# The second layer's feed-forward of a two-layer diffusion backbone, in two phases: gate and up first, then down as one seven-product multiplication

## Chip, cores and metric
One core of a Trainium2 chip. The metric is the device time of one execution in microseconds (us); smaller is better. The kernel before takes 3269.39 us (median of 3 runs, 3269.04 to 3269.75).

## What is computed
The reference is a two-layer backbone over 1024 latent and 256 context tokens of width 1024. Everything is float32. Each layer ends with a gated feed-forward; in the second layer (layer 1) it runs on the 1024 latent tokens only:

```
def swiglu(a, wg, wu, wd):
    return (jax.nn.silu(a @ wg) * (a @ wu)) @ wd
...
h = h + g2 * swiglu(modulate(rmsnorm(h, g), sh2, sc2), wg, wu, wd)
```

`wg` and `wu` are 1024 x 2816, `wd` is 2816 x 1024. Tiles of 128 make 22 hidden tiles, handled as 11 pairs.

## The kernel before, in words
Activations lie with features on the partitions and tokens along the row, so `[128, 8, 1024]` is a whole stream. A float32 product is made as three matmuls of rounded parts: weight-high x activation-high, weight-high x activation-low, weight-low x activation-high. So every weight block is split into a high part (a rounding copy) and a low part (block minus high), and so is every activation.

`mixer_ffn(..., "l1", ...)` (line 1588) holds the attention's output projection, the norm, and the feed-forward of layer 1. Each engine has its own program, and they meet only through semaphores. The first pair of hidden tiles is computed plainly (`column`, L2001). The other ten pairs run in the loop `each(pe, mid.iters)` (L2100), one pair per iteration:

- **Gate and up.** Each is a product of a 2x2 block matrix of weights (2 hidden tiles by 2 halves of the 1024 inputs) with a 2x2 block matrix of activations (2 halves of the inputs by 2 halves of the tokens). It is done with seven block products (`product`, L2042, 12 matmuls of 128x128 by 128x512 each) where eight would be the plain way. The sums of activation blocks are made once (`factors`, L2494; rounded by `factor_high` L2261 and `factor_low` L2504; `third_low` L1898). The sums of weight blocks are made on GpSimd for each pair (`combine`, L1851: 4 for the gate, 4 for the up).
- **Down.** For the pair before, in the plain way: `down_halves` (L2058) has two calls of 48 matmuls, with the gated pair as the other operand. VectorE adds each result to the residual stream at once (`use`, L2479; 16 additions of 128x512 per pair).

One iteration is 84 + 84 + 96 = 264 matmuls. Who does what besides: GpSimd makes all 18 weight halves of an iteration, each by a small settling instruction (L1841), a high part (L1847) and a low part (L1849), and the 8 weight sums (L1853). VectorE adds the seven products up into the four blocks of the gate and of the up (`add_product`, L2508, one operand in PSUM), multiplies the two (`gated_product`, L2541, both operands in SBUF) and makes the low part of the gated blocks (L2538). ScalarE copies each first product (L2267), applies silu (L2274) and makes the high part of the gated blocks (L2282). SyncE issues all weight loads (L1766, 512 KB each), six per iteration, each as soon as its slot is free. The order in which PE takes the products is written out by hand:

```
for x, P in enumerate((1, 2, 6, 7, 5, 4, 3)):
    if x == 6:
        pe.wait_ge(s["first"], i * 2 + 2)
    product(i, UP[x], 7 + x, P)
...
with each(pe, mid.iters) as i:
    gate_products(i)
    down_halves(i, 1, DOWN[2:])
    up_products(i)
for c in range(2):
    down_halves(mid.iters, c, (2 * c, 2 * c + 1))
```

So after the loop the last pair's down product is left: 96 matmuls, which can start only when the last gated blocks are split. Their additions and the output stores (L1800) follow each other to the end. Ahead of the loop, PE works off the four plain blocks while GpSimd and VectorE prepare the sums and the first weight halves.

## Time and profile before

| | |
|---|---|
| median of the runs | 3269.39 us |
| the profiled execution, span from first to last instruction | 3271.7 us |
| TensorE busy with matmuls | 3100.0 us (95%) |
| GpSimd, VectorE, ScalarE busy | 1887.5, 1864.1, 1003.9 us |
| mean granted TensorE clock | 0.979 |
| layer-1 feed-forward loop and its end | 2664 to 3271.7 us of the span |

The profiled execution gives no other time of its own than its span. PE is TensorE (matmul), PEld its weight load, DVE VectorE, ACT ScalarE, POOL GpSimd, SP SyncE. PEclk or "clock" is the granted clock of TensorE as a share of 2.4 GHz. A wait stands behind `<-` with the engine that ended it.

### The profile page before, as it was taken

How to read it: one execution, taken by the hardware profiler on the slowest of the kernel's cores; microseconds unless marked ns; L12 is line 12 of the kernel's file. 1: busy time of each engine (PE TensorE's matmuls, PEld its weight loads, DVE VectorE, ACT ScalarE, POOL GpSimd, SP SyncE). 2: the span in 40 equal slices, each digit the busy share in tenths (PEclk: the TensorE clock that was granted, in tenths of full speed). 3: DMA queues.
4: the chain of work that ended last, by engine and by line, in shares of the span. 5: the costliest groups of instructions: out<-in, count | busy, mean ns of one | idle time of the engine just before them, and what ended most of it. 6: DMA issues, size and time to landing. Idle time of an engine off the chain costs nothing. (4 is left out here: it accounts for less than half of the span.)

```text
span 3271.7 us, 43749 instructions
## 1 busy us (share of the span) xinstructions
PE 3100.0 (95%) x14814; PEld 2549.7 (78%) x14814; DVE 1864.1 (57%) x2502; ACT 1003.9 (31%) x1761; POOL 1887.5 (58%) x1700
## 2 busy tenths in 40 slices
PE   7998998999999999999898979999998999999999
PEld 6777876788888888888786757777776778888887
DVE  5585665555444444444535557777766765454454
ACT  4323675140000000000333447676672311010110
POOL 3584775652222222222433258888888688888884
PEclk9999998999999999999999989999999999999999
DMA  6367223322122121211122441111114111111112
GB/s 234 111 201 202 69 57 120 123 71 67 63 64 64 64 64 58 63 59 59 51 80 98 144 137 40 47 40 39 47 29 146 61 45 58 45 51 58 52 47 81
DMA packets 123537, 262.52 MB, mean 80 GB/s; under 512 B 35184, under 2 KB 66160, under 8 KB 123312
## 3 DMA queue, kind: packets, MB, share of 16 engines
q1 hardware_dynamic: 110256, 217.76, 21.2%
q10 hardware_dynamic: 13184, 43.52, 4.4%
q8 instruction: 54, 0.88, 0.1%
q14 instruction: 43, 0.35, 0.0%
HBM read 217.60 MB, written 43.58 MB: 80 GB/s over the span
## 5 line engine op out<-in xcount | busy, mean ns | idle before, releaser
L1546 POOL TENSOR_TENSOR a_pl<-a_p,a_ph 128x512 fp32r<-128x512 f32 x320 | 450.7, 1430 | 103.4 <-ACT a_p L1491 98.4
L2483 DVE SCALAR_TENSOR_TENSOR residual<-ps,mod,residual 128x512 f32<-128x512 f32 (+1 forms) x440 | 302.8, 696 | 312.0 <-PE ps L164 312.0
L128 POOL TENSOR_TENSOR small<-ident 128x1 f32<-128x1 f32 x108 | 41.6, 385 | 704.0 <-PE ps L164 407.3
L164 PE MATMUL ps<-mixed_hi,l_whi 128*128 128x512 f32 (+1 forms) x1200 | 426.4, 355 | 6.0 <-PE ps L164 4.0
L164 PE MATMUL ps<-mixed_lo,l_whi 128*128 128x512 f32 (+1 forms) x1200 | 425.5, 355 | 0.0
L164 PE MATMUL ps<-mixed_hi,l_wlo 128*128 128x512 f32 (+1 forms) x1200 | 425.2, 354 | 0.0
L164 PE MATMUL ps<-hidden,l_whi 128*128 128x512 f32 (+1 forms) x1056 | 284.2, 357 | 6.3 <-POOL l_wlo L139 5.1
L164 PE MATMUL ps<-a_q,a_k 97*128 97x512 f32 x960 | 273.2, 398 | 1.2 <-POOL a_q L1565 1.2
L164 PEld LDWEIGHTS ps<-mixed_hi,l_whi 128*128 128x128 f32 x1200 | 227.3, 189 | 40.0 <-issue 8.1
L164 PEld LDWEIGHTS ps<-mixed_lo,l_whi 128*128 128x128 f32 x1200 | 227.4, 189 | 31.5
L164 PEld LDWEIGHTS ps<-mixed_hi,l_wlo 128*128 128x128 f32 x1200 | 227.1, 189 | 31.7
L1490 ACT ACTIVATE a_ph<-ps 128x512 fp32r<-128x512 f32 x320 | 192.4, 601 | 179.9 <-PE ps L164 179.0
L139 POOL TENSOR_TENSOR l_wlo<-l_raw,l_whi 128x1024 fp32r<-128x1024 f32 x88 | 230.6, 2620 | 7.3
L164 PE MATMUL ps<-hidden,whi 128*128 128x512 f32 x704 | 221.0, 396 | 6.5 <-POOL wlo L1849 3.5
L1392 DVE TENSOR_REDUCE a_top<-ps 128x1 f32<-128x512 f32 x256 | 172.3, 687 | 95.6 <-PE ps L1316 95.6
L164 PEld LDWEIGHTS ps<-hidden,l_whi 128*128 128x128 f32 x1056 | 188.2, 190 | 35.4 <-POOL l_wlo L139 5.2
L2255 ACT ACTIVATE hidden<-gated 128x512 fp32r<-128x512 f32 (+1 forms) x70 | 39.5, 565 | 564.2 <-DVE gated L2472 564.1
L164 PEld LDWEIGHTS ps<-a_q,a_k 97*128 97x128 f32 x960 | 179.9, 191 | 38.3 <-issue 1.4
L1849 POOL TENSOR_TENSOR wlo<-raw,whi 128x512 fp32r<-128x512 f32 x144 | 187.2, 1300 | 12.0
L1491 ACT ACTIVATE a_p<-ps 128x512 f32<-128x512 f32 x320 | 193.2, 604 | 0.0
L164 PE MATMUL ps<-hidden,l_wlo 128*128 128x512 f32 (+1 forms) x528 | 187.7, 356 | 0.0
L2472 DVE TENSOR_TENSOR gated<-gated,ps 128x512 f32<-128x512 f32 (+1 forms) x70 | 42.1, 604 | 217.2 <-PE ps L164 208.4
(355 smaller groups left out, 7413.6 us busy)
## 6 DMA issues: line engine op xcount, KB each, us to landing
l_raw<-in_w_ffn SPq DMA_DIRECT2D x66, 512.0 KB, 3.6
raw<-in_w_ffn SPq DMA_DIRECT2D x66, 512.0 KB, 3.7
l_vraw<-in_mod_t ACTq DMA_DIRECT2D x48, 512.0 KB, 3.7
f_vraw<-in_mod_t ACTq DMA_DIRECT2D x24, 512.0 KB, 4.1
a_k<-scratch_k SPq DMA_DIRECT2D x32, 320.0 KB, 7.0
f_raw<-in_w_in SPq DMA_DIRECT2D x16, 512.0 KB, 5.2
l_raw<-in_w_out SPq DMA_DIRECT2D x16, 512.0 KB, 3.8
raw<-in_w_out SPq DMA_DIRECT2D x16, 512.0 KB, 4.5
```

The source lines that it names most:

```text
L128: e.nc.gpsimd.tensor_tensor(e.spare[:, 0:1], e.ident[:, 0:1], e.ident[:, 0:1], ALU.mult)
L139: nc.gpsimd.tensor_tensor(e.wlo[:, s, 0:n], e.raw[:, s, 0:n], e.whi[:, s, 0:n].bitcast(F32), ALU.subtract).then_inc(e.split_done, 1)
L164: last = nc.tensor.matmul(out, a, b, start=at == 0, stop=at == n - 1)
L1392: nc.vector.tensor_reduce(top[:, q:q + 1, c], e.ps[:, bank:bank + BANK], AX.X, ALU.max).then_inc(s["auxr"], 1)
L1490: nc.scalar.activation(ph[:, kk % 2, c], b, ACT.Exp).then_inc(s["exp"], 1)
L1491: nc.scalar.activation(p[:, kk % 2, c], b, ACT.Exp).then_inc(s["exp"], 1)
L1546: nc.gpsimd.tensor_tensor(pl[:, kk % 2, c], p[:, kk % 2, c], ph[:, kk % 2, c].bitcast(F32), ALU.subtract).then_inc(s["pl"], 1)
L1849: nc.gpsimd.tensor_tensor(wl[:, slot(pos), :], of, wh[:, slot(pos), :].bitcast(F32), ALU.subtract).then_inc(s["half"], 1)
L2255: nc.scalar.activation(hh[:, y, a:a + w], hm[:, a:a + w], ACT.Copy).then_inc(s["hi"], 1)
L2472: nc.vector.tensor_tensor(hm[:, a:a + w], sg[:, a:a + w], e.ps[:, 3 * BANK + a:3 * BANK + a + w], ALU.mult).then_inc(s["prod"], 1)
L2483: last = nc.vector.scalar_tensor_tensor(h[:, m, a:a + w], e.ps[:, o:o + w], e.mod[:, g, c:c + 1], h[:, m, a:a + w], ALU.mult, ALU.add)
```

## The change
`mixer_ffn1` takes the place of `mixer_ffn` for layer 1. Its first part (output projection, norm, first pair) issues the same matmuls. Then:

- **Phase one**, ten iterations: only the seven gate products and the seven up products of a pair (168 matmuls), through seven weight slots and seven PSUM banks. ScalarE makes the high parts of the 14 weight halves (`weight_high`), GpSimd the 14 low parts and the 8 sums, with no settling instruction. The gated blocks are kept unsplit. VectorE makes four sums of them (`hidden_factors`), and SyncE stores the seven blocks (1.84 MB, 14336 bytes per partition) to a DRAM scratch (`store_hidden`). In SyncE's program this store stands between the loads of the next gate weights and the loads of the next up weights.
- **Phase two**: the down product as a single 2x2 block product over the whole hidden size: seven products of 11 steps each, 12 matmuls per step (924 in all). For each step, one hidden block (256 KB) is loaded back from the scratch and split (high on ScalarE, low on VectorE), and one weight block of 128x512 is split (high on ScalarE, low on GpSimd). In products 3 to 6 of the order GpSimd also makes one weight sum per step for a later product. All down weights (44 loads of 256 KB) are brought into memory that the products have left. Each product is added into one to four blocks of the residual stream: 56 additions of 128x512, where there were 176.

Parts of the diff (lines that only say `...` stand for what is left out):

```diff
+GATE_ORDER = (1, 2, 7, 6, 5, 4, 3)
+DOWN_ORDER = (1, 2, 4, 7, 6, 5, 3)
+DOWN_INTO = {1: ((0, 0), (0, 1), (1, 0), (1, 1)), 2: ((0, 0),), 4: ((1, 0),), 7: ((1, 0), (1, 1)), 6: ((0, 1), (1, 0), (1, 1)),
+             5: ((0, 1), (1, 1)), 3: ((0, 1),)}
+DOWN_PLACE = {1: "11", 2: "12", 4: "22", 7: "11", 6: "11", 5: "21", 3: "12"}
+HIDDEN_SLOT = {(0, 0): 0, (1, 0): 1, (0, 1): 5, (1, 1): 6}
+T4, T3, T2, T1 = 2, 3, 4, 5
+DOWN_GROUPS = ((0, 1), (2, 3, 4), (5, 6, 7), (8, 9, 10))
+BRING, BRAW = 6, 8
...
+        DOWN = {"11": X1 + X3[0:3], "12": X3[3:8] + X4[0:6], "22": X4[6:8] + X5[4:8] + X6[0:5], "21": X6[5:8] + X7}
+        FREED = {"11": [1] * 8 + [3] * 3, "12": [3] * 5 + [4] * 6, "22": [4] * 2 + [5] * 4 + [6] * 5, "21": [6] * 3 + [7] * 8}
...
+                def store_hidden(pair):
+
+                    sp.wait_ge(s["tprod"], pair * 4 + 4)
+                    sp.dma_start(e.scratch["hidden"][bass.ds(pair, 1), :, :].rearrange("o p f -> p (o f)"),
+                                 hid[:, 0:7, :].rearrange(flat)).then_inc(s["hstored"], 16)
+
+                def load_hidden(st):
+
+                    P, k = divmod(st, pairs)
+                    if st >= BRAW:
+                        sp.wait_ge(s["blo"], st - BRAW + 1)
+                    if k == pairs - 1 and P == 0:
+                        sp.wait_ge(s["hstored"], 16 * pairs)
+                    sp.dma_start(b_raw(st), e.scratch["hidden"][k, :, P * BANK:(P + 1) * BANK]).then_inc(b_full[st % BRAW], 16)
+
+                def load_down(q, k):
+
+                    sp.wait_ge(s["product"], LASTI * PRODUCTS + 7 + FREED[q][k])
+                    f, z = int(q[0]) - 1, int(q[1]) - 1
+                    sp.dma_start(DOWN[q][k], w_ffn[4 * pairs + 2 * k + f, :, z * BANK:(z + 1) * BANK]).then_inc(down_full[q, group_of(k)], 16)
...
+                with each(sp, LASTI) as i:
+                    load_mid(i + 1, 1, i * HALVES + 6)
+                    load_mid(i + 1, 0, i * HALVES + 7)
+                    store_hidden(i + 1)
+                    load_mid(i + 1, 3, i * HALVES + 13)
+                    load_mid(i + 1, 2, i * HALVES + 14)
+                sp.wait_ge(s["half"], mid.iters * HALVES)
+                sp.wait_ge(s["hstored"], 16 * (pairs - 1))
+                for st in range(4):
+                    load_hidden(st)
+                for k in range(8):
+                    load_down("11", k)
+                for st in range(4, BRAW):
+                    load_hidden(st)
+                for k in range(8, pairs):
+                    load_down("11", k)
+                store_hidden(pairs - 1)
+                for st in range(BRAW, steps):
+                    load_hidden(st)
+                    k = st - BRAW
+                    if k < pairs:
+                        load_down("12", k)
+                    elif k < 2 * pairs:
+                        load_down("22", k - pairs)
+                        load_down("21", k - pairs)
+                    if k == 3 * pairs:
...
+                def matrix(i, j, p0, x0, between=None):
+
+                    a11, a12, a21, a22 = raw_half(j, 0), raw_half(j, 1), raw_half(j + 1, 0), raw_half(j + 1, 1)
+                    half(i, p0, a11)
+                    arrived(i, j + 1)
+                    pool.wait_ge(s["half"], i * HALVES + p0 + 1)
+                    combine(i, x0, a11, a11, a21, ALU.subtract)
+                    half(i, p0 + 1, a12)
+                    half(i, p0 + 2, a11)
+                    pool.wait_ge(s["half"], i * HALVES + p0 + 3)
+                    combine(i, x0 + 1, a11, a22, a11, ALU.subtract)
+                    if between:
+                        between()
+                    half(i, p0 + 3, a11)
+                    combine(i, x0 + 2, a12, a12, a11, ALU.subtract)
+                    combine(i, x0 + 3, a21, a21, a22, ALU.add)
+                    half(i, p0 + 4, a21)
+                    half(i, p0 + 5, a22)
+                    half(i, p0 + 6, a12)
...
+                def down_low(st):
+
+                    P, k = divmod(st, pairs)
+                    q = DOWN_PLACE[DOWN_ORDER[P]]
+                    pool.wait_ge(s["ahi"], st + 1)
+                    nc.gpsimd.tensor_tensor(half_slot(st, 1), DOWN[q][k], half_slot(st, 0).bitcast(F32), ALU.subtract).then_inc(s["alo"], 1)
+
+                def down_combine(st):
+
+                    P, k = divmod(st, pairs)
+                    a11, a12, a21, a22 = (DOWN[q][k] for q in ("11", "12", "21", "22"))
+                    if not 2 <= P <= 5:
+                        return
+                    if P == 2:
+                        pool.wait_ge(down_full["21", group_of(k)], 16 * len(DOWN_GROUPS[group_of(k)]))
+                        pool.wait_ge(s["alo"], k + 1)
+                    if P == 3:
+                        pool.wait_ge(s["alo"], st + 1)
+                    if P == 5:
+                        pool.wait_ge(s["alo"], pairs + k + 1)
+                        pool.wait_ge(s["asum"], pairs + k + 1)
+                    dst, a, b, op = {2: (a11, a11, a21, ALU.subtract), 3: (a11, a22, a11, ALU.subtract), 4: (a21, a21, a22, ALU.add),
+                                     5: (a12, a12, a11, ALU.subtract)}[P]
+                    nc.gpsimd.tensor_tensor(dst, a, b, op).then_inc(s["asum"], 1)
...
+                matrix(0, 0, 0, 0, third_low)
+                with each(pool, LASTI) as i:
+                    matrix(i, 2, 7, 4)
+                    matrix(i + 1, 0, 0, 0)
+                matrix(LASTI, 2, 7, 4)
+                for st in range(steps):
+                    down_low(st)
+                    down_combine(st)
...
+                DRAINED = (1, 1, 3, 2, 6, 5, 7)
+                MADE = {7: "t3lo", 6: "t2lo", 5: "t1lo", 4: "t4lo"}
+
+                def gate_products(i):
+
+                    for x, P in enumerate(GATE_ORDER):
+                        pe.wait_ge(s["uadd"], i * 7 + DRAINED[x])
+                        if P in MADE:
+                            pe.wait_ge(s[MADE[P]], 4)
+                        if x == 3:
+                            pe.wait_ge(s["prod"], 3 * n)
+                        product(i, x)
+
+                def up_products(i):
+
+                    for x in range(7):
+                        pe.wait_ge(s["gadd"], i * 7 + DRAINED[x])
+                        product(i, 7 + x)
+
+                def down_step(st):
+
+                    P, k = divmod(st, pairs)
+                    pe.wait_ge(s["alo"], st + 1)
+                    pe.wait_ge(s["blo"], st + 1)
+                    for x in range(4):
+                        if k == 0 and x == 0 and P < 2:
+                            pe.wait_ge(s["uadd"], 7 * mid.iters + (3, 7)[P])
+                        if k == 0 and P >= 2:
+                            pe.wait_ge(s["out"], before[P - 2] + len(DOWN_INTO[DOWN_ORDER[P - 2]]) * (x + 1))
+                        o = (P % 2 * 4 + x) * BANK
+                        w = slice(x * 128, (x + 1) * 128)
+                        for z, (la, lb) in enumerate(((0, 0), (0, 1), (1, 0))):
+                            last = nc.tensor.matmul(e.ps[:, o:o + BANK], half_slot(st, la)[:, w], b_piece(st, lb), start=k == 0 and z == 0,
+                                                    stop=k == pairs - 1 and z == 2)
+                        if k == pairs - 1:
+                            last.then_inc(s["bank"], 1)
+                        elif x == 3:
+                            last.then_inc(s["step"], 1)
+                    if k == pairs - 1:
+                        pe.wait_ge(s["bank"], P * 4 + 4)
+                        pe.sem_inc(s["step"], 1)
+
+                pe.wait_ge(s["silu"], 3 * n)
+                with each(pe, mid.iters) as i:
+                    gate_products(i)
+                    up_products(i)
+                for st in range(steps):
+                    down_step(st)
...
+                def weight_high(i, pos, free=True):
+
+                    j, x, made = ((0, 0, 0), (0, 1, 0), (0, 0, 1), (0, 0, 2), (1, 0, 4), (1, 1, 0), (0, 1, 3))[pos % 7]
+                    jj = pos // 7 * 2 + j
+                    if made:
+                        act.wait_ge(s["wsum"], i * 8 + pos // 7 * 4 + made)
+                    else:
+                        act.wait_ge(e.raw_full[mid.slots[jj]], mid.filled(i, jj))
+                    if free:
+                        act.wait_ge(s["product"], i * PRODUCTS + pos - 6)
+                    nc.scalar.activation(half_slot(pos, 0), raw_half(jj, x), ACT.Copy).then_inc(s["half_hi"], 1)
...
+                def down_high(st):
+
+                    P, k = divmod(st, pairs)
+                    p = DOWN_ORDER[P]
+                    if P < 3:
+                        act.wait_ge(down_full[DOWN_PLACE[p], group_of(k)], 16 * len(DOWN_GROUPS[group_of(k)]))
+                    else:
+                        act.wait_ge(s["asum"], (P - 3) * pairs + k + 1)
+                    if st < 7:
+                        act.wait_ge(s["product"], mid.iters * PRODUCTS - 6 + st)
+                    else:
+                        act.wait_ge(s["step"], st - 6)
+                    nc.scalar.activation(half_slot(st, 0), DOWN[DOWN_PLACE[p]][k], ACT.Copy).then_inc(s["ahi"], 1)
+
+                def hidden_high(st):
+
+                    act.wait_ge(b_full[st % BRAW], 16 * (st // BRAW + 1))
+                    if st < BRING:
+                        act.wait_ge(s["product"], mid.iters * PRODUCTS - 7 + (2 if st < 4 else 5))
+                    else:
+                        act.wait_ge(s["step"], st - BRING + 1)
+                    nc.scalar.activation(b_piece(st, 0), b_raw(st), ACT.Copy).then_inc(s["bhi"], 1)
+
+                def gate_copy(i):
+
+                    act.wait_ge(s["uprod"], i * 4 + 4)
+                    act.wait_ge(s["product"], i * PRODUCTS + 1)
+                    nc.scalar.activation(quarter[0, 1], e.ps[:, 0:BANK], ACT.Copy).then_inc(s["first"], 1)
+
+                def up_copy(i):
+
+                    act.wait_ge(s["hstored"], i * 16 + 16)
+                    act.wait_ge(s["product"], i * PRODUCTS + 8)
+                    nc.scalar.activation(hid[:, HIDDEN_SLOT[0, 1], :], e.ps[:, 0:BANK], ACT.Copy).then_inc(s["first"], 1)
+
+                def gate_part(i):
+                    gate_copy(i)
+                    for x in range(7):
+                        weight_high(i, 7 + x)
+                        if x in (2, 6):
+                            for z in ((0,) if x == 2 else (1, 2, 3)):
+                                act.wait_ge(s["gadd"], i * 7 + (1, 5, 6, 7)[z])
+                                q = quarter[((0, 0), (1, 0), (1, 1), (0, 1))[z]]
+                                nc.scalar.activation(q, q, ACT.Silu).then_inc(s["gsilu"], 1)
...
+                for pos in range(7):
+                    if TAKEN[pos] is not None:
+                        block_used(e, act, first, 0, TAKEN[pos])
+                    if pos == 5:
+                        for k in range(4):
+                            factor_high(hi[:, k, BANK:2 * BANK], whole[:, k, 1, :], "t1hi")
+                    weight_high(0, pos, False)
+                for k in range(4):
+                    act.wait_ge(s["t1lo"], k + 1)
+                    factor_high(factor[:, k, 1, :], whole[:, k, 2, :], "t4hi")
+                act.wait_ge(s["prod"], 3 * n)
+                with each(act, LASTI) as i:
+                    gate_part(i)
+                    up_copy(i)
+                    for x in range(7):
+                        weight_high(i + 1, x)
+                gate_part(LASTI)
...
+                def hidden_factors(at, uprod):
+
+                    b11, b12, b21, b22 = block_of(0, 0), block_of(0, 1), block_of(1, 0), block_of(1, 1)
+                    if uprod is not None:
+                        dve.wait_ge(s["uprod"], uprod)
+                    else:
+                        dve.wait_ge(s["prod"], 3 * n)
+                    nc.vector.tensor_tensor(hid[:, T3, :], b22, b12, ALU.subtract).then_inc(s["tprod"], 1)
+                    nc.vector.tensor_tensor(hid[:, T1, :], b12, b11, ALU.subtract).then_inc(s["tprod"], 1)
+                    dve.wait_ge(s["tprod"], at * 4 + 2)
+                    nc.vector.tensor_tensor(hid[:, T2, :], b22, hid[:, T1, :], ALU.subtract).then_inc(s["tprod"], 1)
+                    dve.wait_ge(s["tprod"], at * 4 + 3)
+                    nc.vector.tensor_tensor(hid[:, T4, :], b21, hid[:, T2, :], ALU.subtract).then_inc(s["tprod"], 1)
+
+                def hidden_low(st):
+
+                    dve.wait_ge(s["bhi"], st + 1)
+                    nc.vector.tensor_tensor(b_piece(st, 1), b_raw(st), b_piece(st, 0).bitcast(F32), ALU.subtract).then_inc(s["blo"], 1)
+
+                def up_adds(i, last=False):
+
+                    b11, b12, b21, b22 = block_of(0, 0), block_of(0, 1), block_of(1, 0), block_of(1, 1)
+                    dve.wait_ge(s["hstored"], i * 16 + 16)
+                    dve.wait_ge(s["first"], i * 2 + 2)
+
+                    def add(x, pos, dst, of):
+                        add_product(i, 7 + pos, dst, of, "uadd", i * 7 + 7 + x)
+
+                    add(1, 1, b11, b12)
+                    gated_product(i, 0)
+                    add(2, 3, b12, b12)
+                    add(3, 2, b22, b12)
+                    add(4, 4, b12, b12)
+                    if last:
+                        hidden_low(0)
+                        hidden_low(1)
+                    add(5, 5, b21, b22)
+                    gated_product(i, 1)
+                    add(6, 4, b22, b22)
+                    gated_product(i, 2)
+                    if last:
+                        hidden_low(2)
+                        hidden_low(3)
+                    add(7, 6, b12, b12)
+                    gated_product(i, 3)
+                    hidden_factors(i + 1, i * 4 + 8)
...
+            hid, gated = e.sbuf(c)("hidden1", [128, 7, BANK], F32), e.sbuf(c)("gated1", [128, 2, LAT], F32)
+            mixer_ffn1(e, stream, h, hi, lo, acts_at, dram["w_out1"], dram["w_ffn"][1], (gated[:, 0, :], gated[:, 1, :]), hid, out, mixp)
...
-        paired += [("g", 2 * p), ("g", 2 * p + 1), ("h", 2 * p - 2), ("h", 2 * p - 1), ("u", 2 * p), ("u", 2 * p + 1)]
-    paired += [("h", HT - 2), ("h", HT - 1)]
+        paired += [("g", 2 * p), ("g", 2 * p + 1), ("u", 2 * p), ("u", 2 * p + 1)]
+    paired += [("h", x) for x in range(HT)]
```

## Rows read from the trace of the kernel before

**Rows 1.** The page: span and busy time of the engines.
```profile
span 3271.7 us, 43749 instructions
PE 3100.0 (95%) x14814; PEld 2549.7 (78%) x14814; DVE 1864.1 (57%) x2502; ACT 1003.9 (31%) x1761; POOL 1887.5 (58%) x1700
```

**Rows 2.** The chain of waits, 2892 to 2953 us: start, us, work.
```profile
2892.48 10.88 PE ps L164 x48
2903.36 8.16 PE ps L2054 x36
2911.52 10.88 PE ps L164 x48
2922.40 29.92 PE ps L2054 x132
```

**Rows 3.** Windows: stretch, length, busy PE, PEld, DVE, ACT, POOL, then clock, DMA.
```profile
2664.00:2723.84 59.84, 59.84 (x265) 49.57 (x265) 29.93 (x38) 6.14 (x10) 50.55 (x68) 1.00 0.17 53
...
3241.00:3255.00 14.00, 11.42 (x38) 9.22 (x39) 6.25 (x10) 0.63 (x1) 0.00 (x0) 0.76 0.20 76
```

**Rows 4.** The chain of waits at the end, 3180 to 3272 us.
```profile
3240.64 2.94 issue
3243.58 24.85 PE ps L164 x96
...
3268.46 0.75 DVE residual L2483
```

**Rows 5.** PE's timeline where the loop starts, idle before in brackets.
```profile
2632.28 0.39 PE L2054 MATMUL ps<-o_hi,whi 128*128 128x512 f32 x1
...
2643.80 0.72 PE L2054 MATMUL ps<-l_factor,whi 128*128 128x512 f32 x2 [3.21 <-POOL l_factor L1902]
...
2650.34 1.21 PE L164 MATMUL ps<-hidden,whi 128*128 128x512 f32 x2 [3.52 <-POOL wlo L1849]
```

**Rows 6.** The chain of waits at the same place.
```profile
2650.34 13.66 PE ps L164 x48
2664.00 8.16 PE ps L2054 x36
```

**Rows 7.** Instruction groups, 2664 to 3240 us: busy, mean ns, idle before.
```profile
L1849 POOL TENSOR_TENSOR wlo<-raw,whi 128x512 fp32r<-128x512 f32 x136 | 175.6, 1291 | 11.3
L2511 DVE TENSOR_TENSOR squares<-squares,ps 128x512 f32<-128x512 f32 x77 | 52.7, 684 | 69.2 <-PE ps L2054 68.6
L1853 POOL TENSOR_TENSOR l_spare<-raw 128x512 f32<-128x512 f32 x38 | 52.0, 1370 | 1.5
L1853 POOL TENSOR_TENSOR raw<-raw 128x512 f32<-128x512 f32 x38 | 49.1, 1293 | 3.0
L2282 ACT ACTIVATE hidden<-gated 128x512 fp32r<-128x512 f32 x38 | 24.1, 633 | 163.7 <-DVE gated L2544 163.7
```

**Rows 8.** Timelines of POOL and of DVE, 2590 to 2700 us.
```profile
2637.01 6.66 POOL L1902 TENSOR_TENSOR l_factor<-l_whole,l_factor 128x512 fp32r<-128x512 f32 x4
...
2614.26 0.69 DVE L2500 TENSOR_TENSOR l_whole<-l_whole 128x512 f32<-128x512 f32 x1
...
2637.41 6.82 DVE L2506 TENSOR_TENSOR o_lo<-l_whole,o_hi 128x512 fp32r<-128x512 f32 x4
```

**Rows 9.** Line L2544, gated products: ns min/median/max.
```profile
L2544 DVE TENSOR_TENSOR gated<-gated,squares x20: 691/1685/1774, 2700.3 to 3241.4; 128x512 f32<-128x512 f32 x20
```

**Rows 10.** Line L1766, weight loads: issue ns min/median/max, then landing us.
```profile
L1766 SPq DMA_DIRECT2D raw<-in_w_ffn x62: 328/333/435, 2613.1 to 3223.9; - x62
...
DMA to landing us min/median/max: 3.2/3.7/5.4
```

**Rows 11.** DMA, 1632 to 1648 us in 40 slices, and SP's timeline there.
```profile
GB/s 0 0 0 0 0 0 379 389 389 420 389 410 389 420 410 399 410 399 399 410 420 399 389 420 379 410 410 410 410 399 379 215 195 174 379 369 358 389 389 430
...
1633.64 7.88 SPq L1789 DMA_DIRECT2D scratch_h<-residual  x8
```

451 lines of the change are left out of this document (447 added, 4 removed).

## The prediction, made before the changed kernel was run

> **What bounds the kernel now.** I read the page first. TensorE is busy 95% of a span of 3271.7 us [rows 1], so a change of the layer-1 feed-forward is worth what it does to TensorE there. The chain of waits through the loop comes next: 10.88 + 8.16 + 10.88 + 29.92 = 59.84 us, and every piece is matmuls [rows 2]. The windows say the same of a whole iteration: busy PE fills all 59.84 us at clock 1.00, GpSimd has 50.55 us, VectorE 29.93, ScalarE 6.14 [rows 3]. An iteration has 264 matmuls, so one costs 59.84 / 264 = 0.2267 us, and a block product of 12 costs 2.72 us. The loop has no slack in TensorE and no loss either. Losses stand at its two ends. Behind the loop TensorE idles 2.94 us and then needs 24.85 us for 96 matmuls [rows 4], where 96 x 0.2267 is 21.76: 3.1 us more, in a window whose clock is 0.76 [rows 3], so part of it ran at the lower of the two levels, right after that idle. Together 6.0 us. Ahead of the loop, product 0 starts at 2632.28 and idles of 3.21 and 3.52 us follow [rows 5]; the 48 matmuls after the second take 13.66 us in place of 10.88 [rows 6]. From 2632.28 to 2664.00 are 31.7 us for 4 products and 48 matmuls (21.8 us): 9.9 us lost.
>
> **The sum, part by part.** In the following, e is the end of an iteration's last product.
>
> Matmuls. Down falls from 11 x 96 = 1056 to 77 x 12 = 924. The rest is the same. 132 x 0.2267 = **29.9 us gained**, TensorE's own time.
>
> Who feeds TensorE in phase one. An iteration is 168 matmuls, 38.08 us. GpSimd keeps 14 low parts at 1.29 us and 8 sums at 1.33 [rows 7], 28.7 us; the high parts and settling leave it. ScalarE takes 14 copies at 0.63 (the row of a like copy of 128x512), 8.9 us, with room for them. Both fit on average, so what counts is when each may begin.
>
> The loads. SyncE issues, in order: the store of the seven blocks, which waits for the last of the four new sums on VectorE, and behind it the loads of the up weights, needed by product 7, at e + 7 x 2.72 = 19.04. The loads' slots are free earlier; this wait holds them. When is the last sum done? At e - 1.9 VectorE has behind it: 3 gated products, 2 additions from PSUM (0.68 [rows 7], 0.72 with the hand-over) and 4 sums. Seven of these read two SBUF operands. Such an operation takes 0.69 us with GpSimd idle, and four beside GpSimd's tensor_tensor took 6.82, 1.7 each, while four of GpSimd took 6.66, that is 1.67 in place of 1.29 [rows 7, 8]; they take turns. The gated products show both, 0.69 to 1.77 [rows 9]. Bounds for the last sum: e + 4.6 (all at 0.7) and e + 11.6 (all at 1.7). GpSimd is at work throughout, on the next gate weights, with two short pauses where it waits for ScalarE; taking turns I get 1.3 on average, e + 8.9.
>
> Then the DMA. A 0.52 MB load lands 3.7 us after issue (least 3.2) [rows 10]. In the burst of 512 KB stores the queue moves 0.40 MB per us, first bytes 0.8 us after the issue [rows 11]. So a load is about 2.2 us fixed (3.2 or 3.7 less 1.3 of data, 1.9 to 2.4). Store 1.84 MB and two loads 1.05 MB: 7.1 us. The first up block (issued second of the two) lands at e + 8.9 + 7.1 + 2.2 = e + 18.2. From there GpSimd's chain to the low part that product 11 waits for is 5 low parts, 4 sums, 3 uncovered copies on ScalarE, hand-overs and one turn lost to VectorE: 6.5 + 5.3 + 1.9 + 0.4 + 0.4 = 14.5, so e + 32.7. TensorE wants it at e + 11 x 2.72 = 29.9: **2.8 us late**, 1.2 of it already at product 7. This happens in iterations 1 to 9 (iteration 0's blocks are loaded ahead): **25 us lost**. With the bounds of the sums it is 0 to 5.5 per iteration, 0 to 50 us. The Trainium skill ("DMA: Bandwidth & Descriptors", section on the anatomy of one DMA) gives 2.0 us plus bytes / 436 GB/s, for the GpSimd path; by it the 2.88 MB take 8.6 us in place of my 9.3, and the sum would be 6 us lower.
>
> Start of the loop. GpSimd is relieved of the high parts, but ScalarE makes the first one only after its silus, and T1's rounding stands behind the fifth high part. By hand, the third product's factors are ready on time (before: the 3.21 us), and product 4 waits about 3.9 us for VectorE's `t1lo`; an idle that long was followed by the lower level here, 2.8 us [rows 6]. Loss 6.7 against 9.9: **3.2 us gained**. Bounds: 9.9 gained, 3 lost.
>
> From phase one to two. SyncE waits for all weight halves (about e - 5.7), then issues four hidden and then the down loads; the first weight group is the fifth and sixth transfer, 1.57 MB, landed at e + 0.3. ScalarE and GpSimd need 2.8 more, so TensorE begins at e + 3.1. VectorE, though, has `hidden_low(0)` written ahead of its last additions: it waits there till e + 1.7, with 3 gated products, 3 additions and 4 sums queued, and `hidden_low(4)` behind them. Five low parts and seven others at 1.0 to 1.4 and the additions: about e + 17.5, where step 4 wants it at e + 10.9. **6.6, say 7 us lost**, the lower level being hidden in that wait. Bounds 3 and 12.
>
> Phase two. Per step TensorE has 2.72, ScalarE 1.3, VectorE at most 1.7 and 0.75 for an eviction, GpSimd in 44 of 77 steps 1.25 + 1.25 + 0.38 (one turn lost) = 2.9: 0.2 too much, 8 us over 44 steps, against a lead of six steps less the chain, 13.6 us. **0**. The loads (at most three of 256 KB per step) have over 20 us of lead.
>
> The end. The last steps run on with no idle ahead; the last additions and stores are as before. The 6.0 us of [rows 4] go: **6.0 gained**.
>
> Sum: -29.9 + 25 - 3.2 + 7 + 0 - 6.0 = -7 us. The profiled execution's own time is its span, 3271.7, 2.3 above the median 3269.4; I take the difference over to the median: **3262.4 us**. A measurement of this kernel tells about 0.2% (6.5 us) from no change, so this stands on that edge. The case's own range: 1.5 to 3.8 us of wait per iteration, 3251 to 3272.
>
> **Rivals.** (a) The loads arrive in time. If VectorE's sums mostly meet a pausing GpSimd they end near e + 6, the blocks land at e + 15.4 and nothing waits. For it: the gated products' least 0.69. Against: their median 1.69 [rows 9]. It gives 3262.4 - 25 = 3237 us.
>
> (b) Slower: the clock falls in the loop. If the sums end at e + 10.5 instead of 8.9, the block lands at e + 19.8, the idle before product 7 is 2.9 us, and an idle of 2.94 was enough for the lower level and 3 us more [rows 3, 4]. Each iteration then loses 2.9 + 2.8 = 5.7, nine 51 in place of 25: 3288 us. The point is an idle of about 2.9. Against: taking turns exactly gives 1.2.
>
> (c) Slower and smaller: a turn costs the full length. If GpSimd lost 0.68 per turn and not 0.38, its phase-two step would be 3.2, 44 steps 21 us against 13.6 of lead, 7.5 lost; the sums would end 1.2 later, 11 us over nine iterations. 3281 us. Against: 1.67, not 1.97, in [rows 8]. This is the rule of the Trainium skill ("SBUF — State Buffer", section on the two separate sides): the shared port pair is an exclusive lock held for the whole instruction, and the loser blocks fully. By that rule it would be this case; the trace shows turns, but shorter ones.
>
> **How the numbers follow.** Forecast 0.60, (a) 0.13, (b) 0.15, (c) 0.12. Of the forecast's own range, somewhat more than half lies below 3262.9 (0.35), most of the rest within 0.2% (0.21), a little above. Faster 0.13 + 0.35 = 0.48, same 0.24 with an edge of (c), slower 0.28. The range takes in (a) and (b) by a hair: 3236 to 3288.
>
> **What would show it.** Right: in phase one idle of TensorE of about 1 us ahead of product 7 and 1.5 ahead of product 11, once per iteration, ended by GpSimd low parts, a period of 40.9 us from iteration 1 on, clock 1.00; SyncE's store issued about 9 us after e; one wait of some 3 us where phase two starts, and one at its step 4 ended by VectorE; 2.72 us per step after, to the end. Wrong: a period of 38.08 (a), a period near 43.8 with a clock below 1 (b), waits on GpSimd in the fifth or sixth of the down products (c), or a wait in phase two ended by ScalarE or a load.

## The result, and the profile after: 3281.7 us, slower

| | before | after |
|---|---|---|
| median of the runs | 3269.75 us (3264.3 to 3273.7) | 3281.66 us (3279.2 to 3287.8) |
| span of the profiled execution | 3271.7 us | 3279.2 us |
| TensorE busy | 3100.0 us | 3083.9 us |
| ratio after / before, 95% interval | | 1.004 [1.003, 1.0051] |

The kernel is slower by some 12 us. The time lies in the range of the prediction and on the other side of zero from its forecast. Runs of one kernel spread over 3 to 11 us here. In the traces 3 us arise before the loop: its product 0 starts between 2627.9 and 2631.1 in the changed kernel and in the edits of it that leave TensorE's and ScalarE's work up to there alone. So the ledgers below run from product 0 of the loop to TensorE's end.

The page of the kernel after, answering to [rows 1]:

```profile
span 3279.2 us, 43340 instructions
PE 3083.9 (94%) x14682; PEld 2529.9 (77%) x14682; DVE 1879.1 (57%) x2459; ACT 1139.4 (35%) x2011; POOL 1851.2 (56%) x1347
```

The 132 matmuls are gone (14814 to 14682), which is worth 29.9 us, and yet TensorE is only 16 us less busy: more matmuls than before ran at the lower clock. TensorE's timeline after, from product 0 of the loop to its last matmul; idle before each in brackets:

```profile
2628.67 0.39 PE L3068 MATMUL ps<-o_hi,l_wh 128*128 128x512 f32 x1
...
2643.01 0.79 PE L3068 MATMUL ps<-o_hi,whi 128*128 128x512 f32 x1 [3.30 <-DVE o_lo L3383]
2648.67 0.78 PE L3068 MATMUL ps<-l_factor,whi 128*128 128x512 f32 x2 [0.18 <-DVE l_factor L3383]
...
2693.82 0.50 PE L3068 MATMUL ps<-o_hi,l_wh 128*128 128x512 f32 x1 [0.45 <-POOL l_wl L2916]
2706.14 0.50 PE L3068 MATMUL ps<-o_hi,whi 128*128 128x512 f32 x1 [0.97 <-POOL wlo L2916]
2735.99 0.50 PE L3068 MATMUL ps<-o_hi,l_wh 128*128 128x512 f32 x1 [2.36 <-POOL l_wl L2916]
2748.30 0.50 PE L3068 MATMUL ps<-o_hi,whi 128*128 128x512 f32 x1 [0.97 <-POOL wlo L2916]
2778.14 0.50 PE L3068 MATMUL ps<-o_hi,l_wh 128*128 128x512 f32 x1 [2.35 <-POOL l_wl L2916]
...
3031.07 0.78 PE L3068 MATMUL ps<-o_hi,l_wh 128*128 128x512 f32 x1 [2.07 <-POOL l_wl L2916]
3056.32 0.76 PE L3104 MATMUL ps<-o_hi,l_wh 128*128 128x512 f32 x1 [4.27 <-POOL l_wl L2958]
3071.99 0.68 PE L3104 MATMUL ps<-o_hi,whi 128*128 128x512 f32 x1 [1.94 <-DVE o_lo L3422]
3093.19 0.47 PE L3104 MATMUL ps<-o_hi,whi 128*128 128x512 f32 x1 [0.30 <-POOL wlo L2958]
3123.69 0.47 PE L3104 MATMUL ps<-o_hi,whi 128*128 128x512 f32 x1 [0.30 <-PE ps L3104]
...
3275.51 0.39 PE L3104 MATMUL ps<-o_hi,wlo 128*128 128x512 f32 x1
```

Read it by its regular places. Product 7 of an iteration (`l_wh`, ended by GpSimd's `l_wl`) starts at 2693.82, 2735.99, 2778.14: a period of 42.17 us, where 168 matmuls need 38.08. Then two waits where phase two begins (3056.32, 3071.99), and one of 0.30 at the boundary of each down product, which TensorE itself ends (`<-PE ps`): at its last step it waits for its own `bank` count. A product there takes 3123.69 - 3093.19 = 30.50 us, not 29.92.

The ledger, from product 0's start to the end of the last matmul: before 2632.28 to 3268.43, 636.15 us; after 2628.67 to 3275.92, 647.25 us, 11.1 more.

| | predicted | in the trace |
|---|---|---|
| matmuls | -29.9 | -29.9 |
| loop, iterations 1 to 9 | +25 | +35.3 (0.8 once, 4.08 eight times, 1.9 to the last product's end) |
| start of the loop, up to product 7 of iteration 0 | -3.2 | -2.6 |
| from phase one to two, up to product 1 of down | +7 | +11.2 |
| phase two | 0 | +3.2 |
| end | -6.0 | -6.0 |
| sum | -7 | +11.2 |

One iteration, number 2, as VectorE has it (the up additions L3388, the gated products L3403, the four sums L3412 to L3417). Product 11 starts at 2706.14, so e = 2714.30:

```profile
2707.94 0.69 DVE L3388 TENSOR_TENSOR hidden<-hidden,ps 128x512 f32<-128x512 f32 x1 [13.85 <-ACT hidden L3232]
...
2713.54 1.26 DVE L3403 TENSOR_TENSOR hidden<-hidden,gated 128x512 f32<-128x512 f32 x1
...
2717.23 1.39 DVE L3403 TENSOR_TENSOR hidden<-hidden,gated 128x512 f32<-128x512 f32 x1
2718.66 1.66 DVE L3412 TENSOR_TENSOR hidden<-hidden 128x512 f32<-128x512 f32 x1
2720.24 1.77 DVE L3413 TENSOR_TENSOR hidden<-hidden 128x512 f32<-128x512 f32 x1
2722.05 0.69 DVE L3415 TENSOR_TENSOR hidden<-hidden 128x512 f32<-128x512 f32 x1
2722.77 1.67 DVE L3417 TENSOR_TENSOR hidden<-hidden 128x512 f32<-128x512 f32 x1
```

SyncE's queue, then ScalarE's and GpSimd's first work on the block of product 7:

```profile
2724.61 0.36 SPq L2830 DMA_DIRECT2D scratch_hidden<-hidden  x1
2725.23 0.34 SPq L2824 DMA_DIRECT2D l_raw<-in_w_ffn  x1
2725.84 3.50 SPq L2824 DMA_DIRECT2D raw<-in_w_ffn  x3
...
2733.96 0.63 ACT L3197 ACTIVATE l_wh<-raw 128x512 fp32r<-128x512 f32 x1 [10.23 <-DMA raw<-in_w_ffn]
...
2734.67 1.26 POOL L2916 TENSOR_TENSOR l_wl<-raw,l_wh 128x512 fp32r<-128x512 f32 x1 [7.82 <-ACT l_wh L3197]
```

This is the chain that the prediction named, link by link: sums, store, loads, copy, GpSimd. The last sum ends at 2724.44 = e + 10.1 (forecast 8.9), the block is there at 2733.93, 9.3 after the store's issue (forecast 9.3), and product 11 starts 14.4 later (forecast 14.5). Only the first link is longer. VectorE's additions had waited 13.85 us for `up_copy` (L3232), which stands on ScalarE behind seven high halves and four silus, though its product was done at 2696.5. So VectorE's queue starts late: its second gated product starts at 2713.54 = e - 0.8, and the four sums slip with it.

### The profile page after: what moved, and what is told of

The parts are those of the page before. It is cut to its first block and busy times, and to the rows that moved or that the text cites. A ratio compares the mean times of both kernels' runs of the same rounds, so it can differ in the third digit from the quotient of the medians.

```text
span 3279.2 us, 43340 instructions
## 1 busy us (share of the span) xinstructions
PE 3083.9 (94%) x14682; PEld 2529.9 (77%) x14682; DVE 1879.1 (57%) x2459; ACT 1139.4 (35%) x2011; POOL 1851.2 (56%) x1347
## 5 line engine op out<-in xcount | busy, mean ns | idle before, releaser
L2483 DVE SCALAR_TENSOR_TENSOR residual<-ps,mod,residual 128x512 f32<-128x512 f32 (+1 forms) x264 | 170.5, 660 | 196.3 <-PE ps L164 196.3
L164 PEld LDWEIGHTS ps<-hidden,l_whi 128*128 128x128 f32 x1056 | 188.4, 191 | 35.3 <-POOL l_wlo L139 5.2
L2916 POOL TENSOR_TENSOR wlo<-raw,whi 128x512 fp32r<-128x512 f32 x100 | 136.6, 1382 | 30.5 <-ACT whi L3197 27.4
L3068 PE MATMUL ps<-l_factor,whi 128*128 128x512 f32 x480 | 148.0, 390 | 0.2 <-DVE l_factor L3383 0.2
```

The source lines that it names most:

```text
L164: last = nc.tensor.matmul(out, a, b, start=at == 0, stop=at == n - 1)
L2483: last = nc.vector.scalar_tensor_tensor(h[:, m, a:a + w], e.ps[:, o:o + w], e.mod[:, g, c:c + 1], h[:, m, a:a + w], ALU.mult, ALU.add)
L2916: nc.gpsimd.tensor_tensor(half_slot(pos, 1), of, half_slot(pos, 0).bitcast(F32), ALU.subtract).then_inc(s["half"], 1)
L3068: last = nc.tensor.matmul(e.ps[:, bank:bank + BANK], half_slot(pos, low)[:, w], b, start=k == 0 and x == 0, stop=k == 3 and x == 2)
```

## The experiments

The theory: the loop's loss and most of the turn's hang on one thing, loads held behind a store that waits for VectorE. Rivals: GpSimd itself is too slow; VectorE's turns with GpSimd on their port are all of it; the low clock. All kernels are the changed one with the edit shown.

**1. The store behind the loads.**

```diff
-                    store_hidden(i + 1)
                     load_mid(i + 1, 3, i * HALVES + 13)
                     load_mid(i + 1, 2, i * HALVES + 14)
+                    store_hidden(i + 1)
```

> Edit: in each loop iteration the store of the four blocks and their sums is issued after the loads of raw blocks 3 and 2 instead of before them. Theory (the loads for product 7 are held on SyncE's queue behind a store that waits for VectorE's sums, which end 10.1 after product 11's end, so that the block lands at 19.6 and GpSimd's 14.3 of work follow it): the block is loaded about 11 earlier than in the changed kernel, the 7.8 that GpSimd waits before product 7's first low half go, and the period falls from 42.17 to TensorE's own 38.1. The loop gives back 8 x 4.1 + 0.8 + 1.9, about 33 to 35, and the store, now last in the queue, is out in time for its blocks' next use. Total about 3247 (3245 to 3250). Rival (GpSimd itself, at 1.6 to 1.7 for an operation beside VectorE's sums, is the bound, and the wait for the load only stands in front of it): the period stays above 40, total 3262 or more. Rival (the stall moves: the copy of the next gate product or of up product 0 waits for the later store): the idle time goes over to product 8, some 1 to 3 in each iteration, total 3255 to 3275.

Measured: 3235.7 us, ratio to the kernel before 0.9906 [0.989, 0.9922]; 45.9 less than the changed kernel. SyncE's queue, VectorE's last sum, and TensorE's only wait between 2656 and 3078:

```profile
2698.76 0.33 SPq L2824 DMA_DIRECT2D l_raw<-in_w_ffn  x1
2700.01 0.33 SPq L2824 DMA_DIRECT2D raw<-in_w_ffn  x1
2722.92 0.36 SPq L2830 DMA_DIRECT2D scratch_hidden<-hidden  x1
...
2721.09 1.67 DVE L3417 TENSOR_TENSOR hidden<-hidden 128x512 f32<-128x512 f32 x1
...
3047.56 0.47 PE L3104 MATMUL ps<-o_hi,whi 128*128 128x512 f32 x1 [0.30 <-POOL wlo L2958]
```

The two loads go out 23 us ahead of the store. VectorE's sums end as late as ever, and nobody waits for them: no idle in the loop, period 38.08. That refutes "GpSimd too slow" and "the stall moves". The gain is 11 above what was expected, and those 11 are the turn from phase one to two, which loses 0.6 in place of 11.2: with the loop in time SyncE issues the down phase's first loads at 3000.46, 17 us ahead of the end of phase one's last product (6.3 in the changed kernel), and both waits there are gone. From product 0 to the end: 2629.0 to 3230.3, 601.3 us in place of 647.25, 45.9 less; the loop's 35.3 and 10.6 of the turn's 11.2 are 45.9.

**2. The needed block first, the store still ahead.**

```diff
-                    load_mid(i + 1, 3, i * HALVES + 13)
                     load_mid(i + 1, 2, i * HALVES + 14)
+                    load_mid(i + 1, 3, i * HALVES + 14)
```

> Edit: behind the store, the load of raw block 2 (the first that product 7 of the next iteration needs) is issued before that of raw block 3 instead of after it; the store stays ahead of both. Theory (the landing of block 2 starts the chain of 14.3 to product 7, and it lands last of three transfers that share one rate of 0.4 MB/us): block 2 lands some 1.2 earlier, the period falls from 42.17 to about 41.0, total lower by 9 to 12. Rival (the chain starts with something else, or block 3, now last, takes block 2's place as the late one): no change, within 2.

Measured: 3270.9 us, 10.8 less. Product 7 twice, and the copy of its block:

```profile
2731.02 0.63 ACT L3197 ACTIVATE l_wh<-raw 128x512 fp32r<-128x512 f32 x1 [8.96 <-DMA raw<-in_w_ffn]
...
2733.05 0.50 PE L3068 MATMUL ps<-o_hi,l_wh 128*128 128x512 f32 x1 [1.05 <-POOL l_wl L2916]
...
2773.93 0.50 PE L3068 MATMUL ps<-o_hi,l_wh 128*128 128x512 f32 x1 [1.06 <-POOL l_wl L2916]
```

From the store's issue (2722.94) to the copy are 8.1 us in place of 9.35: one block of 0.52 MB less in front, at the 0.40 MB per us of [rows 11]. The period is 40.88, 1.29 shorter. The landing of this block is the link.

**3. The copy earlier on ScalarE.**

```diff
                         weight_high(i, 7 + x)
+                        if x == 3:
+                            up_copy(i)
...
                     gate_part(i)
-                    up_copy(i)
```

> Edit: on ScalarE the copy of up product 0 is issued after the fourth of the second set of high halves instead of after all seven and the silus. Theory (VectorE's up additions stand idle 13.85 in each iteration because this copy stands behind high halves and silus on ScalarE; the sums' end, and by it the store and the loads behind it, follow): the sums end some 1.1 earlier after product 11, the period falls by as much from 42.17 to about 41.1, total lower by about 9 (5 to 12). Rival (the end of the sums is set by the last products, 12 and 13, and the additions after them, whatever stands ahead): no change, within 2. Rival (the sums' end is not what starts the loads): no change though the sums end earlier.

Measured: 3271.1 us, 10.6 less.

```profile
2704.40 0.69 DVE L3388 TENSOR_TENSOR hidden<-hidden,ps 128x512 f32<-128x512 f32 x1 [7.29 <-ACT hidden L3232]
...
2716.86 0.69 DVE L3403 TENSOR_TENSOR hidden<-hidden,gated 128x512 f32<-128x512 f32 x1
...
2725.10 1.67 DVE L3417 TENSOR_TENSOR hidden<-hidden 128x512 f32<-128x512 f32 x1
...
2738.37 0.50 PE L3068 MATMUL ps<-o_hi,l_wh 128*128 128x512 f32 x1 [0.60 <-POOL l_wl L2916]
...
2779.09 0.50 PE L3068 MATMUL ps<-o_hi,l_wh 128*128 128x512 f32 x1 [0.56 <-POOL l_wl L2916]
```

Product 11 of this iteration starts at 2710.26, e = 2718.42: VectorE's additions begin at e - 14.0 in place of e - 6.4, the second gated product at e - 1.6 in place of e - 0.8, the last sum ends at e + 8.4 in place of e + 10.1, and the period is 40.72, 1.45 shorter. A copy that TensorE never waits for cost the kernel over 10 us. With it the sums end even 0.5 sooner than the forecast's 8.9, and about the forecast's period, 40.9, comes out.

**4. No wait of TensorE for its own bank.**

```diff
-                        if k == pairs - 1:
-                            last.then_inc(s["bank"], 1)
-                        elif x == 3:
+                        if x == 3:
                             last.then_inc(s["step"], 1)
-                    if k == pairs - 1:
-                        pe.wait_ge(s["bank"], P * 4 + 4)
-                        pe.sem_inc(s["step"], 1)
+                        elif k == pairs - 1:
+                            last.then_inc(s["bank"], 1)
```

(VectorE's fourth eviction of a product waits for `step` instead of `bank`.)

> Edit: at the last step of each of the down phase's seven products TensorE no longer waits for its own bank semaphore before it counts the step: the last matmul of the step counts it, and VectorE's fourth eviction waits for that count. Theory (the 0.29 idle before each product's last matmul group's successor and the 0.3 longer step are TensorE waiting for its own matmuls to drain): a product of the down phase takes 29.92 instead of 30.51, total lower by 3.5 to 4.1. Rival (the boundary waits for an eviction of bank 0 or for VectorE's low half instead): another releaser shows at the same places with the same time, total within 1.

Measured: 3279.8 us (five runs from 3276.9 to 3283.7), 1.8 less: between the theory's 3.5 to 4.1 and the rival's 1, and too near to the spread to tell them apart by the time. The trace tells: no idle is left at any boundary of a down product; the last two waits of TensorE are these.

```profile
3059.92 0.64 PE L3104 MATMUL ps<-o_hi,l_wh 128*128 128x512 f32 x1 [4.04 <-POOL l_wl L2958]
...
3075.61 0.47 PE L3104 MATMUL ps<-o_hi,whi 128*128 128x512 f32 x1 [2.94 <-DVE o_lo L3419]
```

The second is 1.0 longer than the 1.94 of the changed kernel, and that is no loss: step 4 starts 15.7 after step 0 in both, when VectorE's low half is ready, and here 8 of the matmuls between ran at the lower level, there 13. Number 7 repeats the edit without the turn's waits.

**5. Sums that don't share the port.**

```diff
-                    nc.vector.tensor_tensor(hid[:, T3, :], b22, b12, ALU.subtract)
+                    nc.vector.tensor_tensor(hid[:, T3, :], b22, e.ps[:, 7 * BANK:8 * BANK], ALU.subtract)
```

(and so for the other three sums)

> Edit, and what it computes otherwise: the four sums of hidden blocks take their last operand from a PSUM bank instead of another hidden block, so the sums' contents are other numbers; count, size, order and destination stay. Theory of what makes the sums late (each takes about 1.67 with both operands in SBUF while GpSimd works, and 0.69 with one in PSUM): the four sums take 2.8 to 3.0 instead of 5.8, they end 3.0 earlier, the period falls from 42.17 to about 39.2 to 39.5, and GpSimd's two operations beside them fall from 1.6 to 1.3; total lower by 22 to 27. Rival (the period is set by GpSimd's or ScalarE's work and not by the sums' end): the sums end earlier and the total changes by less than 5. Rival (turns cost GpSimd more than VectorE): the loop gains more than 30.

Measured: 3251.2 us, 30.5 less; above the range of 22 to 27.

```profile
2715.84 0.69 DVE L3412 TENSOR_TENSOR hidden<-hidden,ps 128x512 f32<-128x512 f32 x1
...
2717.88 0.69 DVE L3417 TENSOR_TENSOR hidden<-hidden,ps 128x512 f32<-128x512 f32 x1
...
2742.51 0.50 PE L3068 MATMUL ps<-o_hi,whi 128*128 128x512 f32 x1 [0.66 <-POOL wlo L2916]
...
2781.70 0.50 PE L3068 MATMUL ps<-o_hi,whi 128*128 128x512 f32 x1 [0.81 <-POOL wlo L2916]
```

The four sums take 2.7 us, not 5.8, and the period is 39.19, 3.0 shorter. Microsecond for microsecond the sums' end is the period. GpSimd's two operations beside the sums take 3.12 together, where 2.6 was expected (3.43 in the changed kernel); they begin beside the last gated product, which still reads two SBUF operands. From product 0 to the end of phase one 27.4 us are gained; the rest is the turn, 3.6, where the wait at step 4 and the slow matmuls behind it are gone too. So the port turns are a real part, 3.0 of the 4.1, but number 1 shows that they cost nothing where no load stands behind them.

**6. The turn from phase one to two alone.** Hidden pairs 8 and 9 are loaded ahead of the last store, and VectorE makes the low halves of steps 4 and 5 ahead of the last four sums.

```diff
+                for st in range(BRAW, pairs - 1):
+                    load_hidden(st)
+                    load_down("12", st - BRAW)
                 store_hidden(pairs - 1)
...
                     gated_product(i, 3)
+                    if last:
+                        hidden_low(4)
+                        hidden_low(5)
                     hidden_factors(i + 1, i * 4 + 8)
```

> Edit on the changed kernel, the loop untouched: at the turn from phase one to phase two the loads of hidden pairs 8 and 9 and two down loads are issued before the last store instead of behind it, and VectorE's low halves of steps 4 and 5 before the last four sums instead of behind them. Theory (of the turn's 11.2, the 4.27 before step 0 come from the late end of the loop, and the rest from these two queues): idle 4.27 before step 0 stays, the 1.94 before step 4 goes, hidden pair 8 lands 7 earlier, product 0 of the down phase loses 1 to 2 instead of 7; total lower by 5 to 6. Rival (GpSimd's low halves at 1.70 each, which alternate with VectorE's work on their shared port, are the bound of the down phase's first product): total lower by 2 at most.

Measured: 3278.7 us, 2.9 less: half of what was expected. TensorE's two starts, then windows (stretch, length, busy PE, clock, DMA share and rate):

```profile
3055.97 0.77 PE L3107 MATMUL ps<-o_hi,l_wh 128*128 128x512 f32 x1 [4.45 <-POOL l_wl L2961]
...
3089.19 0.47 PE L3107 MATMUL ps<-o_hi,whi 128*128 128x512 f32 x1 [0.30 <-PE ps L3107]
```

```profile
3056.00:3059.00 3.00, 3.00 (x7) 0.50 1.05 396
3059.00:3062.00 3.00, 3.00 (x9) 0.53 1.05 386
3062.00:3065.00 3.00, 3.00 (x15) 1.00 0.56 204
```

The wait at step 4 is gone, and the product takes 33.2 us from start to start in place of 36.9. It isn't 30.5, because after the idle of 4.45 the granted clock is 0.50, the level of 1.2 GHz, up to about 3061.6: 13 matmuls 0.43 us apart in place of 0.23, 2.7 us. The changed kernel has the same 13 after its 4.27, but there they lie ahead of a wait for VectorE and cost nothing of their own: step 4 starts 15.7 after step 0 in it and in numbers 2, 3 and 4, with 13, 8, 12 and 8 matmuls at the lower level. Without that wait they are paid. What the edit removes is the 1.94 and the slow matmuls behind it (eight 0.43 apart from 3071.99, 1.7 us). The stretches of the turn's 11.2 are 4.27 + 2.7 + 1.94 + 1.7, and 0.6 at the boundary. The expectation had no place for the clock.

**7. Numbers 1 and 4 together.**

> Edit: the store behind the loads (as in the run where it alone was moved, 3235.7) and the step count by the last matmul instead of a wait of TensorE for its own bank. Theory (each of the seven products of the down phase loses 0.59 at its end to that wait: idle 0.30 and a matmul that starts again at 0.47 instead of 0.39, and each restart): 30.51 per product becomes 29.92, total 3232.0 (3231 to 3233). Rival (VectorE's fourth eviction, which now waits for the step, or GpSimd's low halves, dense in this phase, set the pace): 3235 to 3237.

Measured: 3233.35 us (3231.7 to 3235.4), ratio 0.9888 [0.9874, 0.9902], 2.4 below number 1. From product 0 to the end 2629.87 to 3227.87, 598.0 us in place of 601.3, all of the 3.3 in phase two; phase one takes 388.2 in both. The time is a little above the expected 3231 to 3233. No boundary shows an idle, so neither VectorE nor GpSimd holds the down phase.

**8. and 9. The start of the loop.** In number 8 the first factor's high halves come one place sooner on ScalarE than in number 7; in number 9 the second factor's follow them directly.

```diff
-                    if pos == 5:
+                    if pos == 4:
+                        block_used(e, act, first, 0, 3)
                         for k in range(4):
                             factor_high(hi[:, k, BANK:2 * BANK], whole[:, k, 1, :], "t1hi")
+                        for k in range(4):
+                            act.wait_ge(s["t1lo"], k + 1)
+                            factor_high(factor[:, k, 1, :], whole[:, k, 2, :], "t4hi")
...
-                for k in range(4):
-                    act.wait_ge(s["t1lo"], k + 1)
-                    factor_high(factor[:, k, 1, :], whole[:, k, 2, :], "t4hi")
```

(The last three added lines and the removal are in number 9 alone.)

> Edit: as the run before it, and on ScalarE the four high halves of the first factor are made at the fifth of the first set of weights instead of the sixth, so that they no longer stand behind a high half that waits 8.3 for GpSimd. Theory (the 3.30 before product 4 and the 0.59 before product 7 of iteration 0 hang on VectorE's low halves of this factor): both go, total lower by another 3 to 4, about 3228. Rival (GpSimd's sums for that product come at the same moment, so that it becomes the releaser): 1 at most. Below 3235 this kernel is faster than the kernel before by over 1%.

Measured: 3234.3 us, no gain over number 7; expected 3 to 4. Its TensorE timeline:

```profile
2644.20 0.50 PE L3068 MATMUL ps<-o_hi,whi 128*128 128x512 f32 x1 [0.91 <-POOL wlo L2916]
2651.23 1.09 PE L3068 MATMUL ps<-l_factor,whi 128*128 128x512 f32 x2 [3.98 <-DVE l_factor L3381]
```

The 3.30 went, and 3.98 stand at the next product, for the next factor, which no rival had named.

> Edit: as the kernel with the early first factor, and the high halves of the second factor follow directly behind it on ScalarE, instead of behind two more high halves of weights, the first of which waits 7.9 for GpSimd. Theory (in the run before, the 3.30 at product 4 only moved to a 3.98 at product 5, whose releaser was VectorE's low halves of this second factor): the 3.98 goes down to below 1, product 0 of the loop to TensorE's last matmul takes 593.5 to 595.5 instead of 597.9, total about 3231 (3229.5 to 3232.5; the stretch before the loop varies by 3 between runs). Rival (GpSimd and VectorE, which alternate on these operands at 1.7 each, cannot have both the weights and the factors ready in time, whatever the order on ScalarE): the idle time moves once more, to a high or low half of weights, and the sum from product 0 stays within 1 of 597.9.

Measured: 3229.3 us (3227.2 to 3229.9), ratio 0.9884 [0.9868, 0.9901], just below the expected 3229.5 to 3232.5. TensorE's one wait over 0.2 us from product 0 of the loop to the end:

```profile
2642.26 0.50 PE L3068 MATMUL ps<-o_hi,whi 128*128 128x512 f32 x1 [1.49 <-POOL wlo L2916]
```

From product 0 to the end 2629.29 to 3222.14, 592.9 us; the matmuls alone are 10 x 38.08 + 77 x 2.72 = 590.2. This kernel beats the one before by 38 us and the changed one by 52.

**10. All small mends, the store still ahead** (numbers 2, 3, 4 and 6 together).

> Edit: all the mends but one together: block 2 loaded before block 3, the copy earlier on ScalarE, the two queues at the turn between the phases, and no wait of TensorE for its own bank; the store stays ahead of the loads. Theory (each shortens the one chain sums, store, loads, GpSimd's 14.3, so that they add up: 1.27 and 1.45 off the period of 42.17; 3 at the turn and 2 to 4 in the down phase): period 39.4 to 39.5, total 3251 to 3256, still 18 or more above the kernel whose store alone was moved behind the loads (with the same step count 3233). Rival (the small mends overlap, since with earlier loads something else ends last): period above 40, total above 3260. Rival (once the loop is nearly in time, the rest hides in GpSimd's slack): period 38.1 to 38.6, total below 3245.

Measured: 3254.6 us, ratio 0.9958 [0.9944, 0.9973]; period 39.46 (product 11 at 2788.93 and 2828.39). The links of one chain add up, 1.29 + 1.45 = 2.74 against 42.17 - 39.46 = 2.71, and stay 21 us above the kernel in which the chain is cut (number 7).

## Why the prediction went wrong

- **The sign**: -7 was forecast and 11.2 came out, 18 us more. The loop is 10.3 of them, enough alone to take the sum from -7 to +3; the turn adds 4.2, phase two 3.2 and the start 0.6.
- **Matmuls, -29.9; end, -6.0**: right to a tenth; the idle and the slow matmuls of [rows 4] have no counterpart after.
- **The loads**: the mechanism was right and is shown by number 1. The term that failed is the end of the last sum, forecast at e + 8.9 and measured at e + 10.1, and in its working the step "At e - 1.9 VectorE has behind it" three gated products, two additions and four sums. In the trace the first of these products starts at 2713.54 = e - 0.8, because VectorE was already behind. I had asked when VectorE's operands from TensorE are ready, and not when ScalarE reaches `up_copy` in its own order. The average of "taking turns by hand" held: the seven operations took 1.35 each (forecast 1.3). Number 3 puts the price on the late start, 1.45 per iteration. The other three numbers of the step (9.3 for the transfers, 14.5 for GpSimd's chain, 2.72 per product) held within 0.15. A lateness of 2.8 became 4.1, and over nine iterations 25 became 35.
- On the transfers I had two prices, 9.3 from rows and, as an estimate, 8.6 by the formula for the GpSimd path of the Trainium skill ("DMA: Bandwidth & Descriptors", the anatomy of one DMA). The trace has 9.35 from the store's issue to the copy.
- **From phase one to two, 7**: 11.2. "TensorE begins at e + 3.1" was e + 4.3: SyncE's first load left at e - 6.3, sooner than forecast (e - 5.7), but the first weights landed 7.9 us after it where I had 6.0, while the queue moved 0.23 to 0.37 MB per us and not the 0.40 of [rows 11]. Step 4, forecast at e + 17.5, starts at e + 19.9. "The lower level being hidden in that wait" was right for the 2.7 behind step 0 (number 6), and left out the 1.7 that follow step 4's own wait. The last 0.6 is the boundary's. In its size the step is a child of the late loop: in number 1 only the 0.6 is left. Why the transfers took 7.9 stays open.
- **Phase two, 0**: 3.2. The forecast counted who feeds TensorE and overlooked what TensorE waits for by itself, the `bank` wait in the added code, 0.6 per boundary. Numbers 4 and 7 show it.
- **Start, -3.2**: -2.6; of the waits of [rows 5] one is left, 3.30 ahead of product 4 (forecast 3.9), for VectorE's `t1lo` as said. That the 2.8 for the lower level came out near was luck: product 5 starts 20.0 after product 0 whether 12, 7 or none of product 4's matmuls ran at it, because it waits for VectorE's next factor (numbers 8 and 9), which I had not seen.
- **Rival (a)**, blocks in time: didn't happen. Number 1 brings it about, and its 3235.7 is close to the rival's 3237 partly by luck: the turn lost 0.6 there and not 7, phase two 3.2 and not 0. The median of 1.69 that I held against it was that of one half of the gated products; the other 20 in the kernel before had 0.758:

```profile
L2544 DVE TENSOR_TENSOR gated<-gated,l_third x20: 694/758/1210, 2689.3 to 3236.8; 128x512 f32<-128x512 f32 x20
```

- **Rival (b)**, the clock: its condition all but came (sums at e + 10.1, block at e + 19.6, idle 2.36), and its price didn't. Two iterations in windows, whole columns:

```profile
2734.20:2776.40 42.20, 38.83 (x168) 31.30 (x168) 20.29 (x23) 11.17 (x21) 30.04 (x22) 1.00 0.25 93
2776.40:2818.50 42.10, 39.98 (x168) 32.64 (x168) 20.03 (x23) 11.06 (x21) 30.05 (x22) 0.96 0.25 94
```

  The clock does fall in four of eight such windows, to 0.96 of the whole. The period is the same, 42.15 from 2735.99 without and 42.14 from 2778.14 with: the slower matmuls (39.98 busy against 38.83) use up the 0.97 that TensorE would wait at product 11 for GpSimd, and 0.2 of its next wait at product 7. The clock costs nothing there because GpSimd's chain is the bound.
- **Rival (c)**, a turn that costs the full length: its 3281 us is the measured time, and by coincidence. The sums did end 1.2 later, but because they started late; its 7.5 us in the down phase didn't come, there is no wait for GpSimd after that phase's first product. Beside GpSimd the sums took 1.66, 1.77 and 1.67, against 0.69 with one operand in PSUM (number 5), the size of [rows 8] and less than the 0.69 + 1.29 = 1.98 of a turn of full length. The Trainium skill ("SBUF — State Buffer", the two separate sides) has an exclusive lock for the whole instruction there; the trace agrees that two such operations hold each other up, and not on the size.

By the numbers, the chance for slower was 0.28, and too low: of the forecast's own spread I had drawn "1.5 to 3.8 us of wait per iteration", and the trace has 4.1, where the bounds that I wrote down ran up to 5.5. The sum stood 7 us from zero on a term of nine times an uncertain microsecond.

## To carry over

Where a step is added to an in-order queue, ask first what is queued behind it: here a store with 18 us to spare (landed at 2731.4, its blocks next written at 2749.4) held two loads that had none, and moving one line behind two others was worth 46 us, four times what the whole change had cost. Follow the time at which an engine can start its work through every engine that hands it something, also through a copy that TensorE never waits for. A term that repeats per iteration needs its bounds multiplied too, before a forecast near zero gets a sign.

## What was not expected of the hardware

- After waits of nearly the same length the granted clock went two ways: after 2.07 to 2.39 us ahead of product 7 it fell in five of eight iterations of the changed kernel and not in the others (2.35 at 2778.14 did it, 2.36 at 2735.99 didn't), after 1.94 at step 4 of the down phase it did fall (eight matmuls 0.43 apart), and after 2.94 at the same step of number 4 it didn't (matmul 0.47, windows at 1.00). Idle time alone doesn't tell it; what else does, these runs leave open.
- In these traces a fall of the clock costs only what no later wait takes up. Product 5 of the loop's start is at 20.0 after product 0 in the changed kernel, with all 12 matmuls ahead at the lower level and a wait of 0.18, and in number 3, with none and a wait of 2.65:

```profile
2651.11 1.21 PE L3068 MATMUL ps<-l_factor,whi 128*128 128x512 f32 x2 [2.65 <-DVE l_factor L3383]
```

- A wait of TensorE for the count of its own last matmul shows as 0.30 idle, and it lengthens the product by 0.59 (30.51 against 29.92 without it).
- Product 0 of the loop starts anywhere from 2627.9 to 2631.1 in kernels that have the same work on TensorE and ScalarE up to there. Differences of 2 us need several runs or the ledger from a fixed point.
